# Three row squares moved from ScalarE to VectorE, and the first loads regrouped into four pieces

## The chip, the cores and the metric

The kernel runs on the 8 cores of one Trainium2 chip. Each core has a matrix engine (TensorE, called PE in the profile), a vector engine (VectorE, DVE), a scalar engine (ScalarE, ACT), a general engine (GpSimd, POOL) and a queue engine (SyncE, SP) that issues the loads from memory. All take their instructions in order and wait for one another by semaphores. The metric is the device time of the slowest core, in microseconds (us). Cores exchange nothing while they run, so the slowest core's own chain of work is the time.

## The reference, cut to what matters

One layer of an encoder over 1024 rows of 1024 numbers: a token mixer (gated linear attention beside spatial gating), cross-attention into 256 memory rows, and a SwiGLU feed-forward, each between root-mean-square norms. What the change touches is the first norm and the key and gate columns of the first projection:

```python
def rmsnorm(x, g):
    xf = x.astype(jnp.float32)
    y = xf * lax.rsqrt(jnp.mean(xf * xf, axis=-1, keepdims=True) + EPS)
    return (y * g.astype(jnp.float32)).astype(x.dtype)

xn = rmsnorm(x, norm_mix_pre[l])
h = xn @ w_in[l]          # keys: 256 columns, low-rank gate: 16 columns, and more
...
u_c = jnp.einsum('bnchk,bnchv->nbhkv', k_dec, vc)   # decayed keys times values, per chunk
state = a[..., None] * state + u                    # a recurrence over all earlier chunks
```

Because of the recurrence a row tile needs the decayed keys of every row tile before it.

## The kernel before, in words

Core c computes the 128 output rows of its own tile. For the recurrence it also works through 7 tiles of rows that lie before its own (zeros where there are none): "tile 0" is its own, tiles 1 to 7 are the earlier ones, the nearest first. Every product in full precision is made of three float32r matmuls: an operand is split into a high part (a copy by ScalarE, tile names with `hi` or `high`) and a low part (raw minus high, by VectorE, names with `lo` or `low`), and TensorE multiplies high by high, low by high and high by low (lines 1181 to 1183).

The first third of the program is a pipeline over steps i = 0, 1, 2, ... In step i, TensorE makes the keys and the gate of tile i (`keys`, 24 matmuls of 272 columns, into `key_bank(i)`), turns and multiplies the gate of tile i-1 (`turn_gate`, `gate`), sums the decays of tile i-2 (`suffix`) and adds the outer product of the decayed keys of tile i-3 with its rows (`outer`, 24 matmuls of 256 columns, from tile 1 on). From step 4 on a step holds both, keys and an outer product. Steps 0 to 3 hold keys alone. For this, in step i:

- ScalarE copies the high part of the next tile's columns (`split_to`, line 580), squares a tile's rows with a sum (`square_tile`, line 564: an ACTIVATE and an ACTIVATION_READ_ACCUMULATOR), takes 1/rms as the exponential of a logarithm (`rstd_log`, line 571, `rstd_exp`, line 575), reads the keys and the gate from PSUM scaled by that (`read_ka`, lines 619 and 621), and does the gate's exponentials (`gate_exp` 627, `gate_ln` 631, `decays` 637).
- VectorE makes the low part of the tile's columns (`columns_lo`, line 887), the low part of the gate (`gate_lo`, line 915), and the gate's elementwise parts (`gate_rows` 924, `gate` 933 and 934, `gate_sum` 942, `kdec` 951 and 954, `kdec_lo` 969).

The order on each engine is written out by hand in the loops `for i in range(1, STEPS)`. Nothing is reordered at run time: an instruction that waits holds everything behind it on its engine. The squares of tiles 1, 2 and 3 stand one step ahead in ScalarE's order, right before the logarithm that uses them (`SQUARED_AHEAD`).

All loads go through SP's one queue, in the order of the program: own columns (half), the norm columns, key weights (half), own columns (second half), key weights (second half), then for tile 1 its columns, the own rows (`res`), tile 2's columns, the gate weights (`wg_raw`), the rows of tile 1, the columns of tile 3, the rows of tile 2, and so on in turn, 512 KB each. Slab s of the program holds tile s+1: columns in its first half (`slab_landed`), rows in its second (`rows_landed`). While PE has nothing yet, ten float32 matmuls on constants keep it busy (line 1358).

Of the kernel before, what the change touches and what calls it, by code (L numbers as in the profile page):

```python
# [25 lines left out]
P = 128  # L26
# [19 lines left out]

ORDER = [("x", 7), ("q", 1), ("v", 2), ("sv", 2), ("u", 2), ("g", 2), ("K0", 2), ("wo", 4), ("K1", 2),
# [35 lines left out]
def build(nc, x_tiles, x_own, x_own_t, mem, mem_t, w_ka, columns, weights, w_ffn_c, w_gate, sg_ln_g, sg_ln_b,  # L83
# [14 lines left out]
    SQUARED_AHEAD = (1, 2, 3, TILES - 1)  # L98
# [3 lines left out]
    with ctx:  # L102
# [26 lines left out]
        early = region(KT * KA * 4 * 2 + 2 * KT * KW * 4)  # L129
        wka_raw = place("wka_raw", [P, KT, KA], F32, early)  # L130
        wka_lo = place("wka_lo", [P, KT, KA], F32R, early)
        wka_hi = place("wka_hi", [P, KT, KA], F32R, early + KT * KA * 4)
        kxT_hi = place("kxT_hi", [P, KT, KW], F32R, early + KT * KA * 8)
        kxT_lo = place("kxT_lo", [P, KT, KW], F32R, early + KT * KA * 8 + KT * KW * 4)
# [10 lines left out]
        actT_at = region(4 * K)  # L145
        actT_raw = place("actT_raw", [P, KT, P], F32, actT_at)
        actT_lo = place("actT_lo", [P, KT, P], F32R, actT_at)
# [60 lines left out]
        wg_raw = place("wg_raw", [P, KW], F32, own_at + 8 * K)  # L208
# [6 lines left out]
        VECTORS = [("mem", KT), ("mix", KT), ("x", KT), ("ffn", KT), ("onorm", HEADS), ("bsp", HEADS)]  # L215
        cols = sbuf("cols", [P, sum(w for _, w in VECTORS)])
# [55 lines left out]
        cols_landed, own_landed = sem("cols_landed"), sem("own_landed")  # L272
        ownT_landed = [sem(f"ownT_landed{h}") for h in range(2)]
        wka_landed = [sem(f"wka_landed{h}") for h in range(2)]
# [5 lines left out]
        own_hi_ready, own_lo_ready = sem("own_hi_ready"), sem("own_lo_ready")  # L280
        squared, log_ready, rstd_ready = sem("squared"), sem("log_ready"), sem("rstd_ready")
# [31 lines left out]


# [67 lines left out]
        def _(sp):  # L382
# [161 lines left out]
        def _(act):  # L544
# [8 lines left out]
            def square_tile(i):  # L553

                if i == 0:
                    act.wait_ge(own_landed, 16)
                    rows = res[:, :]
                else:
                    act.wait_ge(rows_landed[i - 1], 16)
                    rows = raw_of(i - 1)[:, D:2 * D]  # L560
                    act.wait_ge(squared, i)
# [5 lines left out]
            def rstd_log(i):  # L567
                act.wait_ge(squared, i + 1)
# [106 lines left out]
            for h in range(2):  # L675
                ks = slice(h * KT // 2, (h + 1) * KT // 2)
                act.wait_ge(ownT_landed[h], 16)
                nc.scalar.activation(actT_hi[:, ks, :], actT_raw[:, ks, :], ACT.Copy).then_inc(own_hi_ready, 1)
                if h == 0:
                    act.wait_ge(cols_landed, 16)  # L680
                act.wait_ge(wka_landed[h], 16)
                for k in range(h * KT // 2, (h + 1) * KT // 2):
# [15 lines left out]
            for i in range(1, STEPS):  # L698
# [17 lines left out]
                if 2 <= i < TILES and i not in SQUARED_AHEAD:  # L716
                    square_tile(i)
# [873 lines left out]
```

## Time and profile before

| | us |
|---|---|
| median of the two runs shown | 305.26 |
| the two runs | 299.87 and 310.65 |
| the profiled execution | 297.88 |
| its longest span, first to last instruction (core 5) | 296.2 |
| its shortest span (core 7) | 293.9 |

The profiled execution is 1.7 us longer than its longest span; that much lies around the instructions. A row of a timeline is: start, duration (us), engine, line, operation, output <- input, shape, and in brackets how long the engine had sat idle before it and what ended that. Durations of neighbours overlap a little, so the distance from one start to the next is what an instruction takes of its engine. The profile names the engines PE, DVE, ACT, POOL and SP; PEclk is the clock granted to PE, as a share of 2.4 GHz.

### The profile page before, as it was taken

Reading aid. Unit: us, or ns where it says so; the run is one execution under the profiler, and the core shown is the slowest. Engines: PE = TensorE matmul, PEld = TensorE weight load, DVE = VectorE, ACT = ScalarE, POOL = GpSimd, SP = SyncE. Lnnn points to the kernel's source line nnn. Section 1 sums busy time; section 2 is a strip of 40 time slices with the busy share of each in tenths; the row PEclk is TensorE's granted clock in tenths of the full one; section 3 lists DMA queues with packets and bytes.
Section 4 is the critical chain, followed back from the end, with each engine's and each line's share of the span. In section 5 each row is a group of like instructions: output and inputs, shape, how many; then the busy total and the mean of one; then the engine's idle time right before and its main releaser. Section 6 shows DMA issues by size and latency. Waiting matters only on the chain.

```text
span 296.2 us, 4368 instructions; the slowest of 8 cores (293.9 to 296.2 us)
## 1 busy us (share of the span) xinstructions
PE 280.2 (95%) x1630; PEld 245.6 (83%) x1630; DVE 238.4 (80%) x323; ACT 226.4 (76%) x361; POOL 22.6 (8%) x50
## 2 busy tenths in 40 slices
PE   4589999999999999999999999999999999999991
PEld 4589899888897799899888889868888888888880
DVE  0647887899978999869994875859999989999803
ACT  2699999998969997659765755669999678987500
POOL 3000314231001200020000000020000000000001
PEclk9959999999999999999999999999999999999998
DMA  7999974445899999995999498999999999999102
GB/s 180 306 331 341 330 274 152 142 144 159 179 316 331 342 344 289 326 355 204 301 256 358 152 282 299 319 315 331 355 334 248 348 349 342 343 346 350 56 0 71
DMA packets 13974, 79.94 MB, mean 270 GB/s; under 512 B 1664, under 2 KB 2048, under 8 KB 6656
## 3 DMA queue, kind: packets, MB, share of 16 engines
q1 hardware_dynamic: 13952, 79.65, 82.7%
q8 instruction: 13, 0.21, 0.3%
q14 instruction: 9, 0.07, 0.1%
HBM read 79.12 MB, written 0.52 MB: 269 GB/s over the span
## 4 chain that ended last, share of the span: by engine, by line
PE 68%; DVE 8%; ACT 4%; issue 2%; POOL 0%; POOLq 0%; DVEq 0%; ACTq 0%
PE ps L1181 22%; PE ps L1182 22%; PE ps L1183 22%; DVE low L889 4%; PE ps L1344 3%; ACT high L582 1%; DVE low L887 1%; DVE memT_lo L962 1%; DVE res L984 1%; ACT junk L660 0%; ACT L776 0%; ACT sq_junk L564 0%; DVE mix L1080 0%; DVE kd_lo L969 0%; ACT state L768 0%
## 5 line engine op out<-in xcount | busy, mean ns | idle before, releaser
L889 DVE SCALAR_TENSOR_TENSOR low<-raw,cols,high 128x512 fp32r<-128x512 f32 (+3 forms) x80 | 71.7, 956 | 6.6 <-ACT high L582 6.5
L1181 PE MATMUL ps<-high,actT_hi 128*128 128x512 f32 (+1 forms) x184 | 70.1, 381 | 0.2 <-DVE low L889 0.2
L887 DVE TENSOR_TENSOR low<-raw,high 128x1024 fp32r<-128x1024 f32 x56 | 66.4, 1226 | 4.6 <-ACT high L580 4.5
L1182 PE MATMUL ps<-high,actT_lo 128*128 128x512 f32 (+1 forms) x184 | 69.2, 376 | 0.0
L582 ACT ACTIVATE high<-raw,cols 128x512 fp32r<-128x512 f32 (+3 forms) x80 | 64.8, 884 | 4.0 <-PE ps L1183 2.8
L580 ACT ACTIVATE high<-raw 128x1024 fp32r<-128x1024 f32 x56 | 56.4, 1052 | 10.7 <-DMA raw<-in_weights 10.6
L1183 PE MATMUL ps<-low,actT_hi 128*128 128x512 f32 (+1 forms) x144 | 54.4, 378 | 0.0
L1181 PEld LDWEIGHTS ps<-high,actT_hi 128*128 128x128 f32 x184 | 34.6, 188 | 7.0 <-issue 0.6
L1182 PEld LDWEIGHTS ps<-high,actT_lo 128*128 128x128 f32 x184 | 34.6, 188 | 5.9
L1183 PEld LDWEIGHTS ps<-low,actT_hi 128*128 128x128 f32 x144 | 27.0, 188 | 5.2
L889 DVE SCALAR_TENSOR_TENSOR low_extra<-raw_extra,cols,high 128x1024 fp32r<-128x1024 f32 (+1 forms) x20 | 22.3, 1171 | 0.3 <-ACT high L582 0.3
L582 ACT ACTIVATE high<-raw_extra,cols 128x1024 fp32r<-128x1024 f32 (+1 forms) x20 | 20.1, 1059 | 1.4 <-PE ps L1183 1.3
L1181 PE MATMUL ps<-wka_hi,high 128*128 128x272 f32 x56 | 18.2, 325 | 0.7 <-DVE low L887 0.7
L1181 PE MATMUL ps<-memT_hi,high 128*128 128x256 f32 x64 | 18.4, 287 | 0.3 <-DVE low L887 0.3
L1183 PE MATMUL ps<-memT_lo,high 128*128 128x256 f32 x64 | 18.1, 283 | 0.0
L1182 PE MATMUL ps<-memT_hi,low 128*128 128x256 f32 x64 | 18.1, 283 | 0.0
L1181 PE MATMUL ps<-kd_hi,high 128*128 128x256 f32 x56 | 17.4, 311 | 0.6 <-DVE kd_lo L969 0.5
L1182 PE MATMUL ps<-wka_hi,low 128*128 128x272 f32 x56 | 17.2, 308 | 0.0
L1181 PE MATMUL ps<-high,hT_hi 128*128 128x512 f32 x44 | 17.2, 392 | 0.0
L1183 PE MATMUL ps<-wka_lo,high 128*128 128x272 f32 x56 | 17.2, 308 | 0.0
L1182 PE MATMUL ps<-high,hT_lo 128*128 128x512 f32 x44 | 17.1, 389 | 0.0
L1183 PE MATMUL ps<-kd_lo,high 128*128 128x256 f32 x56 | 15.8, 282 | 0.0
(209 smaller groups left out, 565.1 us busy)
## 6 DMA issues: line engine op xcount, KB each, us to landing
raw<-in_weights SPq DMA_DIRECT2D x46, 1024.0 KB, 10.5
raw_extra<-in_weights SPq DMA_DIRECT2D x10, 1024.0 KB, 10.5
raw<-in_x_tiles SPq DMA_DIRECT2D x14, 512.0 KB, 16.3
raw_extra<-in_w_ffn_c SPq DMA_DIRECT2D x4, 768.0 KB, 11.7
raw<-in_w_ffn_c SPq DMA_DIRECT2D x4, 768.0 KB, 13.1
wka_raw<-in_w_ka SPq DMA_DIRECT2D x2, 544.0 KB, 7.7
mem_raw<-in_mem SPq DMA_DIRECT2D x1, 1024.0 KB, 20.0
memT_raw<-in_mem_t SPq DMA_DIRECT2D x1, 1024.0 KB, 21.7
```

Of the source, the lines that this page charges most:

```text
L580: ins = nc.scalar.activation(hi_of(s)[:, cs], raw_of(s)[:, cs], ACT.Copy)
L582: ins = nc.scalar.activation(hi_of(s)[:, cs], raw_of(s)[:, cs], ACT.Copy, scale=g)
L887: ins = nc.vector.tensor_tensor(lo_of(s)[:, cs], raw_of(s)[:, cs], hi, ALU.subtract)
L889: ins = nc.vector.scalar_tensor_tensor(out=lo_of(s)[:, cs], in0=raw_of(s)[:, cs], scalar=g, in1=hi, op0=ALU.mult, op1=ALU.subtract)
L962: nc.vector.scalar_tensor_tensor(out=memT_lo[:, k, :], in0=memT_raw[:, k, :], scalar=col["mem"][:, k:k + 1], in1=memT_hi[:, k, :].bitcast( ...
L984: nc.vector.scalar_tensor_tensor(out=res[:, qs], in0=ybuf[:, qs], scalar=rstd_y[:, n:n + 1], in1=res[:, qs], op0=ALU.mult, op1=ALU.add).th ...
L1181: nc.tensor.matmul(dst, fh, mh, start=first, stop=False, skip_group_check=True)
L1182: nc.tensor.matmul(dst, fl, mh, start=False, stop=False, skip_group_check=True)
L1183: return nc.tensor.matmul(dst, fh, ml, start=False, stop=last, skip_group_check=True)
L1344: ins = nc.tensor.transpose(ps[:, TBANK[name][part], k * P:(k + 1) * P], src[:, (first + k) * P:(first + k + 1) * P], ident[:, :])
```

## The change

What it does:

- The squares of tiles 1, 2 and 3 leave ScalarE. VectorE multiplies the tile's rows by themselves and sums them (`tensor_tensor_reduce`), and raises a semaphore of its own, `dve_squared`, on which ScalarE's logarithm waits. The squares of tile 0 and of tiles 4 to 7 stay on ScalarE.
- The own columns, the key weights and the norm columns come as four loads, each with two of the eight 128-row slices of both operands (420 KB with the norm columns, then 400 KB three times), in place of five loads. ScalarE and VectorE split each piece as it comes.
- Tile 1's columns come in two halves, and are split and multiplied in halves.
- `read_ka(0)` stands ahead of the split of tile 2's columns on ScalarE.
- Six matmuls on constants at the start in place of ten.

```diff
+    PIECES = 4
+    PIECE = 2 * (P + KA)
...
-    SQUARED_AHEAD = (1, 2, 3, TILES - 1)
+    NEXT_NORMS = (1, 2, 3, TILES - 1)
+    DVE_SQUARES = 3
...
-            for h in range(2):
-                ks = slice(h * KT // 2, (h + 1) * KT // 2)
-                sp.dma_start(actT_raw[:, ks, :], x_own_t[h].rearrange("p (k n) -> p k n", n=P)).then_inc(
-                    ownT_landed[h], 16)
-                if h == 0:
-                    sp.dma_start(cols[:, :], columns).then_inc(cols_landed, 16)
-                sp.dma_start(wka_raw[:, ks, :], w_ka[h].rearrange("p (k n) -> p k n", n=KA)).then_inc(
-                    wka_landed[h], 16)
-            slab(0)
+            first = NCOLS + PIECE
+            sp.dma_start(open_raw[:, 0:first], opening[0:P * first].rearrange("(p n) -> p n", n=first)).then_inc(
+                open_landed[0], 16)
+            for n in range(1, PIECES):
+                a = NCOLS + n * PIECE
+                o = P * a
+                sp.dma_start(open_raw[:, a:a + PIECE], opening[o:o + P * PIECE].rearrange("(p n) -> p n", n=PIECE)).then_inc(
+                    open_landed[n], 16)
+            sp.dma_start(raw_of(0)[:, 0:D // 2], x_tiles[0, 0, :, 0:D // 2]).then_inc(first_landed, 16)
+            sp.dma_start(raw_of(0)[:, D // 2:D], x_tiles[0, 0, :, D // 2:D]).then_inc(slab_landed[0], 16)
             sp.dma_start(res[:, :], x_own).then_inc(own_landed, 16)
...
             def rstd_log(i):
-                act.wait_ge(squared, i + 1)
+                if 1 <= i <= DVE_SQUARES:
+                    act.wait_ge(dve_squared, i)
+                else:
+                    act.wait_ge(squared, squares_of_act(i))
...
             square_tile(0)
             rstd_log(0)
             rstd_exp(0)
+            read_ka(0)
             split_to(1)
-            read_ka(0)
 
             act.wait_ge(gate_landed, 16)
             nc.scalar.activation(wg[:, :], wg_raw[:, :], ACT.Copy).then_inc(wg_hi_ready, 1)
-            square_tile(1)
             rstd_log(1)
             rstd_exp(1)
...
-                if i + 1 in SQUARED_AHEAD:
-                    square_tile(i + 1)
+                if i + 1 in NEXT_NORMS:
+                    if i + 1 > DVE_SQUARES:
+                        square_tile(i + 1)
                     rstd_log(i + 1)
                     rstd_exp(i + 1)
...
+            def square_tile(i):
+
+                dve.wait_ge(rows_landed[i - 1], 16)
+                if i > 1:
+                    dve.wait_ge(dve_squared, i - 1)
+                rows = raw_of(i - 1)[:, D:2 * D]
+                nc.vector.tensor_tensor_reduce(junk[:, :], rows, rows, 1.0 / D, 0.0, ALU.mult, ALU.add,
+                                               ss[:, i:i + 1]).then_inc(dve_squared, 1)
...
             gate_lo(0)
             columns_lo(1)
 
@@ -1011,6 +1048,7 @@
             lo_rows = slice(GATE_PASS[1], GATE_PASS[2])
             nc.vector.tensor_tensor(wg[lo_rows, :], wg_raw[lo_rows, :], wg[lo_rows, :].bitcast(F32),
                                     ALU.subtract).then_inc(wg_ready, 1)
+            square_tile(1)
             for i in range(1, STEPS):
...
                 if i == 2:
                     columns_lo(3)
+                if i < DVE_SQUARES:
+                    square_tile(i + 1)
...
-            for _ in range(10):
+            for _ in range(6):
                 nc.tensor.matmul(ps[:, 7, KW:KW + P], later[:, :], ident[:, :], start=True, stop=True)
```

ScalarE's order before, from the square of the own rows (`res`) to the split of the third x tile; in the words in brackets `own_landed`, `slab_landed` and `rows_landed` are loads, `squared` and `log_ready` ScalarE's own steps, `ka_done` TensorE's keys:

```order
L564 ACTIVATE sq_junk,ss<-res 128x1024 [waits own_landed]
L571 ACTIVATE ln_ss<-ss,eps 128x1 [waits consts_done,squared]
L575 ACTIVATE rstd<-ln_ss 128x1 [waits log_ready]
L580 ACTIVATE high<-raw 128x1024 [waits slab_landed1]
L619 ACTIVATE a_rows<-ps,rstd 128x2x16 [waits rstd_ready,ka_done]
L621 ACTIVATE k_sb<-ps,rstd 128x256
L694 ACTIVATE wg<-wg_raw 128x256 [waits gate_landed]
L564 ACTIVATE sq_junk,ss<-raw 128x1024 [waits squared,rows_landed0]
L571 ACTIVATE ln_ss<-ss,eps 128x1 [waits squared]
L575 ACTIVATE rstd<-ln_ss 128x1 [waits log_ready]
L580 ACTIVATE high<-raw 128x1024 [waits slab_landed2]
```

And the same stretch with the change (line numbers are those of the changed file):

```order
L584 ACTIVATE sq_junk,ss<-res 128x1024 [waits own_landed]
L594 ACTIVATE ln_ss<-ss,eps 128x1 [waits consts_done,squared]
L598 ACTIVATE rstd<-ln_ss 128x1 [waits log_ready]
L642 ACTIVATE a_rows<-ps,rstd 128x2x16 [waits rstd_ready,ka_done]
L644 ACTIVATE k_sb<-ps,rstd 128x256
L603 ACTIVATE high<-raw 128x1024 [waits slab_landed1]
L717 ACTIVATE wg<-wg_raw 128x256 [waits gate_landed]
L594 ACTIVATE ln_ss<-ss,eps 128x1 [waits dve_squared]
L598 ACTIVATE rstd<-ln_ss 128x1 [waits log_ready]
L603 ACTIVATE high<-raw 128x1024 [waits slab_landed2]
```

The reading of tile 0's keys moved ahead of a split; the square between `wg` and the logarithm is gone, and the logarithm waits for VectorE.

VectorE's order with the change, from the low part of tile 2's columns to the third square (`ISA` is the new instruction, each time followed by a second one that writes the sum):

```order
L910 TENSOR_TENSOR low<-raw,high 128x1024 [waits xT_hi_ready]
L1049 TENSOR_TENSOR wg<-wg_raw,wg 32x256 [waits wg_hi_ready]
L1028 ISA junk,ss<-raw 128x1024 [waits rows_landed0]
L1028 ISA ss 128x1
L947 CAST aT<-ps 128x128 [waits a_turned]
L910 TENSOR_TENSOR low<-raw,high 128x1024 [waits xT_hi_ready]
L956 TENSOR_SCALAR zm<-ps 128x256 [waits z_done]
L957 SCALAR_TENSOR_TENSOR za<-zm,ps 128x256 [waits dve_own]
L938 SCALAR_TENSOR_TENSOR a_rows<-ps,rstd,a_rows 128x16 [waits ka_read,a_read]
L1028 ISA junk,ss<-raw 128x1024 [waits dve_squared,rows_landed1]
L1028 ISA ss 128x1
```

Before, the same rows stand there without the four `ISA` rows. Each square comes behind the low part of the tile's columns and, from the second on, behind the gate's low part.

## Rows read from the trace of the kernel before

**Rows 1.** The page: busy time of each engine, its share of the span, instructions.

```profile
PE 280.2 (95%) x1630; PEld 245.6 (83%) x1630; DVE 238.4 (80%) x323; ACT 226.4 (76%) x361; POOL 22.6 (8%) x50
```

**Rows 2.** Spans and mean granted clock, cores 1 and 5.

```profile
core 1: 295.5 us, clock 0.999
...
core 5: 296.2 us, clock 0.985
```

**Rows 3.** Timeline of PE on core 1: keys of tiles 1 and 2, first outer product, last matmul.

```profile
15.60 0.39 PE L1181 MATMUL ps<-wka_hi,high 128*128 128x272 f32 x1 [1.47 <-DVE low L887]
...
20.10 0.39 PE L1181 MATMUL ps<-wka_hi,high 128*128 128x272 f32 x1 [0.80 <-DVE low L887]
...
33.08 0.39 PE L1181 MATMUL ps<-kd_hi,high 128*128 128x256 f32 x1 [0.23 <-DVE kd_lo L969]
...
289.06 0.39 PE L1183 MATMUL ps<-low_extra,hT_hi 128*128 128x512 f32 x1
```

**Rows 4.** Timeline of core 5: square of the own rows, first outer product, last matmul.

```profile
14.89 1.06 ACT L564 ACTIVATE sq_junk<-res 128x1024 f32<-128x1024 f32 x1 [0.41 <-DMA res<-in_x_own]
...
33.76 0.39 PE L1181 MATMUL ps<-kd_hi,high 128*128 128x256 f32 x1 [0.23 <-DVE kd_lo L969]
...
289.62 0.39 PE L1183 MATMUL ps<-low_extra,hT_hi 128*128 128x512 f32 x1
```

**Rows 5.** Timeline of ACT on core 1, from the own rows to the first decays.

```profile
15.37 1.06 ACT L564 ACTIVATE sq_junk<-res 128x1024 f32<-128x1024 f32 x1 [1.08 <-DMA res<-in_x_own]
...
16.88 0.20 ACT L575 ACTIVATE rstd<-ln_ss 128x1 f32<-128x1 f32 x1
...
17.94 0.27 ACT L619 ACTIVATE a_rows<-ps,rstd 128x32 fp32r<-128x32 f32 x1
...
18.46 0.41 ACT L694 ACTIVATE wg<-wg_raw 128x256 fp32r<-128x256 f32 x1
18.77 1.05 ACT L564 ACTIVATE sq_junk<-raw 128x1024 f32<-128x1024 f32 x1
...
19.94 0.29 ACT L571 ACTIVATE ln_ss<-ss,eps 128x1 f32<-128x1 f32 x1
...
20.38 1.05 ACT L580 ACTIVATE high<-raw 128x1024 fp32r<-128x1024 f32 x1
...
23.51 0.42 ACT L627 ACTIVATE za<-za 128x256 f32<-128x256 f32 x1
...
24.28 1.04 ACT L580 ACTIVATE high<-raw 128x1024 fp32r<-128x1024 f32 x1
...
27.37 0.37 ACT L637 ACTIVATE e_sb<-ps 128x256 f32<-128x256 f32 x1
```

**Rows 6.** Stretches: PE, PEld, DVE, ACT, POOL busy, clock, DMA share, GB/s; core 1, then 5.

```profile
20.00:25.00 5.00, 4.73 (x36) 4.51 (x37) 3.60 (x9) 4.87 (x12) 0.00 (x0) 1.00 1.02 362
...
15.00:21.00 6.00, 5.25 (x24) 5.21 (x24) 2.51 (x4) 5.85 (x13) 0.00 (x0) 0.50 1.00 319
```

**Rows 7.** The own rows' load on core 1, issued at 3.58: us to landing.

```profile
DMA to landing us min/median/max: 11.8/11.8/11.8
```

**Rows 8.** Timeline of DVE on core 1, same stretch.

```profile
18.68 0.23 DVE L915 SCALAR_TENSOR_TENSOR a_rows<-ps,rstd,a_rows 128x16 fp32r<-128x16 f32 x1 [3.13 <-ACT k_sb L621]
18.83 1.21 DVE L887 TENSOR_TENSOR low<-raw,high 128x1024 fp32r<-128x1024 f32 x1
20.07 0.41 DVE L1012 TENSOR_TENSOR wg<-wg_raw,wg 32x256 fp32r<-32x256 f32 x1
...
21.46 1.23 DVE L887 TENSOR_TENSOR low<-raw,high 128x1024 fp32r<-128x1024 f32 x1 [0.64 <-ACT high L580]
22.60 0.42 DVE L933 TENSOR_SCALAR zm<-ps 128x256 f32<-128x256 f32 x1
...
23.39 0.23 DVE L915 SCALAR_TENSOR_TENSOR a_rows<-ps,rstd,a_rows 128x16 fp32r<-128x16 f32 x1
```

**Rows 9.** Groups by shape: a wide VectorE instruction with two f32 SBUF operands, mean ns.

```profile
L889 DVE SCALAR_TENSOR_TENSOR low<-raw,cols,high 128x1024 fp32r<-128x1024 f32 x32 | 39.0, 1279 | 5.3 <-ACT high L582 5.3
```

More of the change, by code:

```diff
@@ L44 @@
 EXTRA = 4
+VECTORS = [("mem", 8), ("mix", 8), ("x", 8), ("ffn", 8), ("onorm", HEADS), ("bsp", HEADS)]
+NCOLS = sum(w for _, w in VECTORS)
+PIECES = 4
+PIECE = 2 * (P + KA)
 ORDER = [("x", 7), ("q", 1), ("v", 2), ("sv", 2), ("u", 2), ("g", 2), ("K0", 2), ("wo", 4), ("K1", 2),
@@ L80, in width, with build @@
     return 2 * HC if SLABS[s][0] == "C" else SW
-def build(nc, x_tiles, x_own, x_own_t, mem, mem_t, w_ka, columns, weights, w_ffn_c, w_gate, sg_ln_g, sg_ln_b,
+def build(nc, x_tiles, x_own, opening, mem, mem_t, weights, w_ffn_c, w_gate, sg_ln_g, sg_ln_b,
           w_spatial, norm_mix_post, norm_x_post, norm_ffn_post, out):
@@ L126, in build @@
         high = sbuf("high", [P, NH, SW], F32R)
[L129 to L134, printed above, removed]
+        cols_at = region(NCOLS * 4)
+        early = region(32 * K)
+        assert early == cols_at + NCOLS * 4
+        open_raw = place("open_raw", [P, NCOLS + PIECES * PIECE], F32, cols_at)
+        cols = open_raw
+        wka_lo = place("wka_lo", [P, KT, KA], F32R, early + PIECES * PIECE * 4)
+        wka_hi = place("wka_hi", [P, KT, KA], F32R, early + PIECES * PIECE * 4 + KT * KA * 4)
+        kxT_hi = place("kxT_hi", [P, KT, KW], F32R, early)
+        kxT_lo = place("kxT_lo", [P, KT, KW], F32R, early + KT * KW * 4)
         keyT_hi = place("keyT_hi", [P, KT, MT * P], F32R, early)
@@ L207, in build @@
         inchunk = sbuf("inchunk", [P, 2])
-        wg_raw = place("wg_raw", [P, KW], F32, own_at + 8 * K)
+        wg_raw = place("wg_raw", [P, KW], F32, own_at + 6 * K)
         wg = sbuf("wg", [P, KW], F32R)
@@ L673, in _ @@
                                                                act_func_set_id=EXP_LN_TABLES))
[L675 to L682, printed above, removed]
-                    nc.scalar.activation(wka_hi[:, k, :], wka_raw[:, k, :], ACT.Copy,
-                                         scale=col["mix"][:, k:k + 1]).then_inc(wka_hi_ready, 1)
-            split_to(0)
+            for n in range(PIECES):
+                act.wait_ge(open_landed[n], 16)
+                nc.scalar.activation(actT_hi[:, 2 * n:2 * n + 2, :], open_x(n), ACT.Copy).then_inc(own_hi_ready, 1)
+                for k in range(2 * n, 2 * n + 2):
+                    nc.scalar.activation(wka_hi[:, k, :], open_wka(k), ACT.Copy,
+                                         scale=col["mix"][:, k:k + 1]).then_inc(wka_hi_ready, 1)
+            act.wait_ge(first_landed, 16)
+            nc.scalar.activation(hi_of(0)[:, 0:D // 2], raw_of(0)[:, 0:D // 2], ACT.Copy).then_inc(first_hi, 1)
+            act.wait_ge(slab_landed[0], 16)
+            nc.scalar.activation(hi_of(0)[:, D // 2:D], raw_of(0)[:, D // 2:D], ACT.Copy).then_inc(xT_hi_ready, 1)
+            next_slab[0] = 1
             square_tile(0)
@@ L715, in _ @@
                     gate_ln(i - 2)
-                if 2 <= i < TILES and i not in SQUARED_AHEAD:
+                if i > DVE_SQUARES and i < TILES - 1:
                     square_tile(i)
@@ L1568, in turned, with opening @@
         return tile.reshape(P, KT, P).transpose(2, 1, 0).reshape(P, D)
+    w_ka = np.concatenate([k, a], axis=1).reshape(KT, P, KA)
+    def opening(tile):
+        own = tile.reshape(P, KT, P).transpose(1, 2, 0)
+        pieces = [np.concatenate([own[2 * n], own[2 * n + 1], w_ka[2 * n], w_ka[2 * n + 1]], axis=1)
+                  for n in range(PIECES)]
+        pieces[0] = np.concatenate([columns, pieces[0]], axis=1)
+        return np.concatenate([piece.reshape(-1) for piece in pieces])
     tiles = x.reshape(CORES, P, D)
@@ L1578 @@
         maps.append(dict(shared, x_tiles=before, x_own=np.ascontiguousarray(tiles[c]),
-                         x_own_t=np.ascontiguousarray(
-                             turned(tiles[c]).reshape(P, 2, D // 2).transpose(1, 0, 2))))
+                         opening=opening(tiles[c])))
     nc = bacc.Bacc("TRN2", target_bir_lowering=False, num_devices=CORES)
-    names = ["x_tiles", "x_own", "x_own_t", "mem", "mem_t", "w_ka", "columns", "weights", "w_ffn_c", "w_gate",
+    names = ["x_tiles", "x_own", "opening", "mem", "mem_t", "weights", "w_ffn_c", "w_gate",
              "sg_ln_g", "sg_ln_b", "w_spatial", "norm_mix_post", "norm_x_post", "norm_ffn_post"]
```

52 lines of the change are left out of this document (32 added, 20 removed).

## The prediction

> **What bounds the kernel now.** I read the busy shares first. TensorE is busy for 95% of the span [rows 1], so whatever is saved must let it start earlier or close one of its gaps. Next come the spans of the cores: all lie between 293.9 and 296.2 us, and the slowest, core 5, has the lowest mean clock [rows 2]. Then I laid the timelines of the cores side by side at one event, the first outer product, with which the second part of the pipeline begins. On core 1 it starts at 33.08 and the last matmul at 289.06, 255.98 us later [rows 3]; on core 5 at 33.76 and 289.62, 255.86 us later [rows 4]. From that event on, both do the same work in the same time, so a delay or gain there goes one for one into the end: its start plus 262.4 us (295.5 - 33.08) is the span. Everything the change touches lies ahead of it, and the question is when that event comes.
>
> What sets it is read on ScalarE. On core 1 it waits 1.08 us for the own rows, squares them from 15.37 on, and has no gap worth naming from there to the first decays at 27.37 [rows 5]. Those 12.00 us are the chain; the outer product follows 5.71 us after the decays (33.08 - 27.37). VectorE is less full in this stretch, 3.60 of 5 us against ScalarE's 4.87 [rows 6]. That is the bait: moving work from the fuller to the emptier engine looks free. But all these instructions wait in order, and such shares do not show who stands behind whom.
>
> **The opening.** Before the own rows the queue now carries 420 + 3 x 400 + 2 x 256 = 2132 KB in six loads; before it was 256 + 20 + 544 + 256 + 544 + 512 = 2132 KB, also in six. The load engines are full in these stretches (a share of 1.00 to 1.02 [rows 6]). The own rows landed 11.8 us after their issue at 3.58 [rows 7], and I let them land when they did; between cores 1 and 5 that moment differs by half a microsecond (15.37 and 14.89 [rows 4, 5]), which is my bound on it, either way. Smaller pieces and halves of tile 1 let TensorE reach tile 1 earlier, by at most the 1.47 us that it waits ahead of 15.60 [rows 3]. I cost that gain at nothing: tile 2's keys, at 20.10, hang on the square of the own rows through ScalarE's order, and not on tile 1. Four matmuls fewer at the start also lie beside this load.
>
> **Moving `read_ka(0)` ahead of the split.** On core 1 the exponential starts at 16.88 and takes 0.20. The pair of reads then starts at 17.11 (0.03 for the handover) and holds ScalarE for 0.52 (17.94 to 18.46), so the split of tile 2's columns starts at 17.63. It is done 1.05 later, at 18.68, and the copy of the gate weights (0.31, 18.46 to 18.77) leaves ScalarE free at 18.89. VectorE starts the low part of tile 2 at 18.71, against 18.83 before [rows 5, 8]. That is 0.1 us, and it is lost in what follows.
>
> **The three squares.** On ScalarE one cost 1.17 us of the queue (18.77 to 19.94 [rows 5]); three give back 3.51. On VectorE no such instruction is in the trace. The nearest is a wide one with two f32 operands in the same memory, 1.28 us for 1024 elements [rows 9]; the order shows a second instruction that writes the sum, and the smallest of VectorE takes 0.15 of its queue (18.68 to 18.83 [rows 8]). I take 1.43. The lower bound is 1.21, the plain subtraction [rows 8] with a free second part; the upper is twice 1.28 plus 0.15, 2.71, if the sum takes its own pass.
>
> Now the waits, on core 1. The order puts each square behind other work of VectorE, and ScalarE's logarithm, at the head of its order, behind the square:
>
> - First: low part of tile 2 from 18.71, 1.14 (21.46 to 22.60), gate weights 0.41, square 1.43: done 21.69. ScalarE, free since 18.89, takes the logarithm at 21.72, so it waited 2.83. Logarithm and exponential take 0.44 (19.94 to 20.38), so the split of tile 3 starts at 22.16; before, 20.38.
> - Second: that split is done at 23.21. VectorE: low part 1.14, the gate's two parts 0.79 (22.60 to 23.39), gate low part 0.15, square 1.43: done 26.75. ScalarE had split (0.95) and read (0.52) until 23.63, and waits 3.15 until 26.78. After 0.44 and the two gate functions (0.77, 23.51 to 24.28) the split of tile 4 starts at 27.99; before, 24.28.
> - Third: the reads come at 28.94 and end 0.63 later, VectorE takes gate low part 0.15, low part 1.14, square 1.43: done 32.32. ScalarE, free at 29.46, waits 2.89 until 32.35, and the first decays start at 32.79; before, 27.37.
>
> So the decays come 5.42 us later. The check: three waits of 8.87 less three squares of 3.51 is 5.36. This is the step on which I stake the forecast: a wait takes the place of each square, and it is more than twice as long, because each square sits between a product of ScalarE's last step and ScalarE's next one. Behind the waiting logarithm stand the splits of tiles 3 and 4 and the first decays, for which TensorE and VectorE then wait too. Nothing of it is won back later, by the constant 255.9 us above.
>
> **The sum.** Core 1: 32.79 + 5.71 + 262.4 = 300.9. Core 5, by its own rows at 14.89: 17.42 later (32.79 - 15.37) the decays, then 5.71 and 262.4: 300.4. Core 5 before lost 1.16 more on the way than core 1 (33.76 - 14.89 against 33.08 - 15.37), with its clock at half from 15 to 21 [rows 6]; with that again it stands at 301.6. The slowest span is thus 300.9 to 301.6, and with the 1.7 us around it 302.6 to 303.3. I forecast 303.0, 5.1 us above the profiled execution's 297.88. That execution is 2.0 below the faster of the two runs shown (299.87) and 7.4 below their median, 305.26, which holds one run of 310.65.
>
> **Rivals.**
>
> - **The relief holds** (not slower). VectorE finds the squares' time beside its other work and ScalarE loses 3.51 us. Half of that at the end, as loads and TensorE's 24 matmuls for each tile come next, is 296.1. For it: VectorE's share. Against: the order, in which the second square cannot start before the gate's low part. It decides at the wait ahead of the second logarithm: below 1.2 us the change gains. Chance 0.09.
> - **The sum costs a second pass.** 2.71 in place of 1.43, three times on the chain: 3.8 more, 306.8. Against: two f32 operands and a scalar ran at 1.28. Chance 0.10. The Trainium skill (Vector Engine (DVE) Microarchitecture Reference, section 7) says that an instruction of the scalar-tensor-tensor shape with two sources that are not bf16 runs at half throughput, as no read port is left for the accumulator; by that the sum would be this rival's. The 1.28 us of rows 9, 0.80 elements a ns, disagrees for one that keeps no sum; no row here has one that does.
> - **TensorE's clock falls in the new waits.** On core 5 the gaps ahead of tile 1 were followed by half clock, 24 matmuls taking 5.25 us [rows 6], about twice their time. The new order has TensorE wait some 2 us in each of three steps. While ScalarE sets the pace this hides. If the clock is low when the outer products begin, one step's 48 matmuls cost about 5 us more, and half of it lies in the way: 2.5 to 5, 305.5 to 308. Chance 0.23. The Trainium skill (TensorE: Matmul & The Clock Gate, section HAM oscillation) says that short bursts between waits for data send the array back to the lower clock at each wait; on cores 1 and 5 the same opening did it on one and not on the other.
> - The pieces land later than the old loads, and with them the own rows: about 1 us. Chance 0.06.
>
> **Numbers.** My case has 0.52. The range is 299.5 to 309: the lower end lies half way from my case to the relief and takes in the cheap square (3 x 0.22 less) and own rows that land half a microsecond early; the upper takes in both dear rivals. About 2%, here 6.0 us or 303.8, can be told from no change. My case lies over it with a third of its chance, 0.17; with the two dear rivals nearly whole and half of the last, slower is 0.49. Faster by over 2% would need more than ScalarE can give, 0.03. The rest, 0.48, is within.
>
> **What would show it.** Waits of ScalarE ahead of lines 594 (the logarithms) on VectorE's line 1028, three of 2.8 to 3.2 us on core 1; the first decays some 17.4 us behind the square of the own rows (12.0 before); the first outer product near 38.5; TensorE's tile 1 earlier, tile 2 unmoved near 20. Wrong if these waits are short, if the square takes another time than 1.43, or if the span after the first outer product is not 262.4.

## The result, and the profile after

The changed kernel takes 305.24 us in its profiled execution, and its median is the same. Against the kernel before it stands at a ratio of **1.0228, interval 1.0194 to 1.0263**: slower by 2.3%, and whether by more than 2% the interval leaves open. Executions in which the cores of a die ran at a lower clock and longer are left out of this and of all later ratios and times (and with them a first execution of experiments 13 and 14); what is left of the kernel before lies from 297.1 to 299.9 us.

The page of the changed kernel (slowest core), the line of busy times that answers to [rows 1], then the spans that answer to [rows 2], with core 6, the slowest now:

```profile
PE 284.3 (94%) x1622; PEld 245.9 (81%) x1622; DVE 241.6 (80%) x332; ACT 223.9 (74%) x358; POOL 21.3 (7%) x50
```

```profile
core 1: 302.6 us, clock 0.996
...
core 6: 303.5 us, clock 0.980
```

The two pages are of different cores, 5 before and 6 now, and core 6 lost some of its clock, as shown below. On core 1 alone PE is busy for 281.0 us, before for 278.6, with fewer instructions (1622 for 1630). A kernel that only waits more would show the same busy time. So there are two losses, not one. Timeline of PE on core 1, which answers to [rows 3]:

```profile
18.13 0.39 PE L1221 MATMUL ps<-wka_hi,high 128*128 128x272 f32 x1 [1.53 <-DVE low L910]
...
23.55 0.33 PE L1265 MATMUL ps<-ident,a_rows 128*128 128x128 f32 x1 [1.61 <-DVE a_rows L938]
...
31.11 0.30 PE L1265 MATMUL ps<-ident,a_rows 128*128 128x128 f32 x1 [1.99 <-ACT decay L663]
...
36.25 0.39 PE L1221 MATMUL ps<-kd_hi,high 128*128 128x256 f32 x1 [0.23 <-DVE kd_lo L992]
...
295.33 0.40 PE L1223 MATMUL ps<-low_extra,hT_hi 128*128 128x512 f32 x1
```

The first outer product comes 3.17 us later than in [rows 3], behind two new waits of PE (1.61 and 1.99 us; before, the first of the two was 0.18 us and the second was not there). But from there to the last matmul it is 259.08 us, where it was 255.98: another 3.10 us, in a part that the change does not touch.

**The first loss** is seen on ScalarE (core 1; answers to [rows 5]), and on VectorE:

```profile
13.41 1.06 ACT L584 ACTIVATE sq_junk<-res 128x1024 f32<-128x1024 f32 x1 [0.52 <-DMA res<-in_x_own]
...
19.83 0.30 ACT L594 ACTIVATE ln_ss<-ss,eps 128x1 f32<-128x1 f32 x1 [2.70 <-DVE ss L1028]
...
24.68 0.29 ACT L594 ACTIVATE ln_ss<-ss,eps 128x1 f32<-128x1 f32 x1 [2.83 <-DVE ss L1028]
...
30.10 0.29 ACT L594 ACTIVATE ln_ss<-ss,eps 128x1 f32<-128x1 f32 x1 [2.65 <-DVE ss L1028]
...
30.53 0.37 ACT L660 ACTIVATE e_sb<-ps 128x256 f32<-128x256 f32 x1
```

```profile
18.55 1.23 DVE L1028 CUSTOM_DVE_ANT_0 junk<-raw 128x1024 f32<-128x1024 f32 x1
19.71 0.08 DVE L1028 DVE_READ_ACCUMULATOR2_ANT ss<- 128x1 f32 x1
```

Three waits on VectorE's sum, 8.18 us together. The first decays come 17.12 us behind the own square; before it was 12.00 on core 1, and 11.99 to 13.16 over the cores. The square and its sum take 1.24 us (18.55 to 19.79).

**On two cores the clock fell as well.** Stretch 30 to 35 us of cores 6 and 1 (columns as in [rows 6]), then core 6's first outer product and last matmul:

```profile
30.00:35.00 5.00, 3.07 (x14) 3.10 (x15) 3.24 (x6) 3.99 (x10) 0.89 (x1) 0.71 1.01 342
...
30.00:35.00 5.00, 3.89 (x29) 3.77 (x29) 3.47 (x10) 4.52 (x12) 0.90 (x1) 1.00 1.02 351
```

```profile
38.73 0.39 PE L1221 MATMUL ps<-kd_hi,high 128*128 128x256 f32 x1 [0.45 <-DVE kd_lo L992]
...
296.83 0.40 PE L1223 MATMUL ps<-low_extra,hT_hi 128*128 128x512 f32 x1
```

A granted clock of 0.71 is a stretch part at 1.2 and part at 2.4 GHz. On core 6 the outer product comes 7.37 us after the decays (31.36), on core 2, with 0.66, 7.38; on the six cores that kept 1.00 it is 5.71 or 5.72, as before. The fall came behind the waits of PE: on core 6 PE waits 1.98 us until 31.93, and the keys' matmuls from 32.41 on start every 0.22 to 0.23 us, where core 1 has 0.12 to 0.13. In experiments 1 and 6 below, which have the same waits, four and two cores show it, at 1.2 to 1.7 us each; in the traces of the other 13 kernels, which do not have the three long waits, no core falls in this stretch. Part of it comes back later: on cores 6 and 2 the way from the outer product to the last matmul is 258.10 and 258.25 us, on the six others 258.84 to 259.20.

**The second loss** sits in every matmul of 512 columns. Two rows of the same phase, before and after (PE, core 1; each the first of a group of three, high by high, high by low, low by high):

```profile
117.78 0.39 PE L1181 MATMUL ps<-high,actT_hi 128*128 128x512 f32 x1
...
123.90 0.39 PE L1181 MATMUL ps<-high,actT_hi 128*128 128x512 f32 x1
```

```profile
118.22 0.40 PE L1221 MATMUL ps<-high,actT_hi 128*128 128x512 f32 x1
...
123.82 0.40 PE L1221 MATMUL ps<-high,actT_hi 128*128 128x512 f32 x1
```

Before, nine groups take 6.12 us, 0.680 each; after, eight take 5.60, 0.700 each. That is 6 to 7 ns more per matmul in these rows, at full clock in both (over all 708 of 512 columns, where PE does not wait, 227.6 ns and 233.3 ns from start to start). Grouped by shape (core 1, count, busy us, mean ns), before and then after:

```profile
L1181 PE MATMUL ps<-high,actT_hi 128*128 128x512 f32 x160 | 63.2, 395 | 0.0
L1182 PE MATMUL ps<-high,actT_lo 128*128 128x512 f32 x160 | 62.4, 390 | 0.0
L1183 PE MATMUL ps<-low,actT_hi 128*128 128x512 f32 x128 | 49.9, 390 | 0.0
L1181 PE MATMUL ps<-memT_hi,high 128*128 128x256 f32 x64 | 18.4, 287 | 0.3 <-DVE low L887 0.3
...
L1182 PE MATMUL ps<-high,hT_lo 128*128 128x512 f32 x44 | 17.1, 389 | 0.0
```

```profile
L1221 PE MATMUL ps<-high,actT_hi 128*128 128x512 f32 x160 | 64.0, 400 | 0.0
L1222 PE MATMUL ps<-high,actT_lo 128*128 128x512 f32 x160 | 63.1, 395 | 0.0
L1223 PE MATMUL ps<-low,actT_hi 128*128 128x512 f32 x128 | 50.7, 396 | 0.0
L1221 PE MATMUL ps<-memT_hi,high 128*128 128x256 f32 x64 | 18.3, 285 | 0.2 <-DVE low L910 0.2
...
L1222 PE MATMUL ps<-high,hT_lo 128*128 128x512 f32 x44 | 17.4, 396 | 0.0
```

The eleven groups of 512 columns sum to some 277 us before and 281 after (these durations overlap); those of 256 columns with memT lose nothing. What the change does alter for them is an address: the norm columns, 160 bytes, now stand ahead of `early`, and every tile behind, among them all weights of these matmuls (actT, hT, memT), moved. The tiles that are streamed against them, `raw`, `low` and `high`, did not.

### The profile page after: what moved, and what is told of

Read it like the earlier page. It is cut to its first block, busy times and chain, and to the rows that moved or that the text cites. A ratio compares the mean times of both kernels' runs of the same rounds, so it can differ in the third digit from the quotient of the medians.

```text
span 303.5 us, 4356 instructions; the slowest of 8 cores (301.4 to 303.5 us)
## 1 busy us (share of the span) xinstructions
PE 284.3 (94%) x1622; PEld 245.9 (81%) x1622; DVE 241.6 (80%) x332; ACT 223.9 (74%) x358; POOL 21.3 (7%) x50
## 4 chain that ended last, share of the span: by engine, by line
PE 76%; DVE 10%; ACT 5%; DMA 3%; issue 3%; SPq 1%; POOL 0%; POOLq 0%; DVEq 0%; ACTq 0%
PE ps L1221 24%; PE ps L1222 24%; PE ps L1223 24%; DVE low L912 4%; DMA res<-in_x_own 3%; PE ps L1387 2%; DVE low L910 2%; ACT high L605 1%; DVE junk L1028 1%; ACT high L603 1%; PE ps L1300 1%; DVE res L1007 1%; DVE kd_lo L992 1%; DVE memT_lo L985 1%; ACT junk L683 0%
## 5 line engine op out<-in xcount | busy, mean ns | idle before, releaser
L912 DVE SCALAR_TENSOR_TENSOR low<-raw,open_raw,high 128x512 fp32r<-128x512 f32 (+3 forms) x80 | 71.7, 957 | 7.3 <-ACT high L605 7.3
L1221 PE MATMUL ps<-high,actT_hi 128*128 128x512 f32 (+1 forms) x184 | 70.9, 385 | 0.2 <-DVE low L912 0.2
L1222 PE MATMUL ps<-high,actT_lo 128*128 128x512 f32 (+1 forms) x184 | 70.0, 380 | 0.0
L605 ACT ACTIVATE high<-raw,open_raw 128x512 fp32r<-128x512 f32 (+3 forms) x80 | 65.2, 884 | 5.1 <-PE ps L1223 3.5
L910 DVE TENSOR_TENSOR low<-raw,high 128x1024 fp32r<-128x1024 f32 x55 | 64.8, 1219 | 4.0 <-ACT high L603 3.6
L603 ACT ACTIVATE high<-raw 128x1024 fp32r<-128x1024 f32 x55 | 55.3, 1052 | 7.4 <-DMA raw<-in_weights 5.4
L912 DVE SCALAR_TENSOR_TENSOR low_extra<-raw_extra,open_raw,high 128x1024 fp32r<-128x1024 f32 (+1 forms) x20 | 22.4, 1172 | 0.5 <-ACT high L605 0.3
L605 ACT ACTIVATE high<-raw_extra,open_raw 128x1024 fp32r<-128x1024 f32 (+1 forms) x20 | 20.1, 1058 | 1.5 <-PE ps L1223 1.5
```

Of the source, the lines that this page charges most:

```text
L603: ins = nc.scalar.activation(hi_of(s)[:, cs], raw_of(s)[:, cs], ACT.Copy)
L605: ins = nc.scalar.activation(hi_of(s)[:, cs], raw_of(s)[:, cs], ACT.Copy, scale=g)
L910: ins = nc.vector.tensor_tensor(lo_of(s)[:, cs], raw_of(s)[:, cs], hi, ALU.subtract)
L912: ins = nc.vector.scalar_tensor_tensor(out=lo_of(s)[:, cs], in0=raw_of(s)[:, cs], scalar=g, in1=hi, op0=ALU.mult, op1=ALU.subtract)
L1221: nc.tensor.matmul(dst, fh, mh, start=first, stop=False, skip_group_check=True)
L1222: nc.tensor.matmul(dst, fl, mh, start=False, stop=False, skip_group_check=True)
```

## The experiments

All were compared with the kernel before on the same chip. "Offset" is how far the weights moved against the streamed slabs, beyond whole steps of 256 bytes. The last two columns are of core 1's trace, in us.

| kernel | offset | ratio to before | first outer product | from it to the last matmul |
|---|---|---|---|---|
| before | 0 | | 33.08 | 255.98 |
| changed kernel | 160 | 1.0228 [1.0194, 1.0263] | 36.25 | 259.08 |
| 1 changed, former addresses | 0 | 1.0137 [1.0098, 1.0177] | 36.12 | 256.09 |
| 2 before, 32 bytes | 32 | 1.0094 [1.0072, 1.0116] | 33.33 | 258.45 |
| 3 new opening alone | 0 | 1.0007 [0.9989, 1.0025] | 32.27 | 255.72 |
| 4 logarithms at point of use | 0 | 1.0030 [1.0006, 1.0053] | 34.13 | 257.34 |
| 5 third square earlier | 0 | 1.0008 [0.9996, 1.0019] | 32.34 | 257.40 |
| 6 changed, 32 bytes | 192 | 1.0192 [1.0175, 1.0209] | 36.77 | 256.93 |
| 7 before, actT by 32 | 32 and 128 | 1.0090 [1.0071, 1.0109] | 34.20 | 258.92 |
| 8 two squares on VectorE | 0 | 1.0014 [0.9998, 1.0030] | 32.41 | 257.03 |
| 9 before, 512 bytes | 0 | 0.9997 [0.9979, 1.0016] | 32.46 | 255.77 |
| 10 before, 128 bytes | 128 | 1.0069 [1.0047, 1.0090] | 32.33 | 258.10 |
| 11 before, 256 bytes | 0 | 1.0001 [0.9987, 1.0014] | 33.46 | 255.73 |
| 12 before, slabs moved too | 0 | 0.9997 [0.9982, 1.0013] | 32.60 | 255.75 |
| 13 no squares | 0 | 0.9969 [0.9952, 0.9987] | 31.23 | 255.70 |
| 14 before, actT_lo alone by 32 | 32 for one | 1.0074 [1.0051, 1.0097] | 32.34 | 257.83 |

### 1 and 2: is it the addresses?

```diff
+        pos[0] += 864
         cols_at = region(NCOLS * 4)
```

> The changed kernel with 864 unused bytes ahead of the norm columns in the on-chip memory, so that the own columns' two parts and every tile behind them stand at their former addresses (multiples of 128 bytes; the change put them 32 bytes past one). Layout theory: the 512-column matmuls, 0.2275 us from start to start before and 0.2333 after, come back to 0.2275; from the first outer product to the last matmul falls from 259.1 to about 256 us on core 1, and the time from 305.2 to about 302 (ratio to the kernel before 1.013). Rival, that the new order or the particular execution made the second part slower: 259 us and 305 stay (1.023).

In the kernel before (2):

```diff
+        pos[0] += 32
         early = region(KT * KA * 4 * 2 + 2 * KT * KW * 4)
```

> The kernel before with 32 unused bytes behind the high parts, so that every tile behind them moves by 32 bytes, and nothing else. Layout theory: first outer product to last matmul grows from 255.9 to about 259 us, the time from 297.8 to about 301 (ratio 1.011), and the 512-column matmuls take 0.233 us from start to start. Rival: no change (1.000).

Both came as the layout theory said: 302.4 us and 300.8. The 864 bytes take 2.8 us off the changed kernel, and 32 bytes cost the kernel before 2.8 us (0.94% of 298) with no other edit. So the second loss is one of addresses; the new order of work has no part in it.

### 3: the opening without the squares

```diff
-    DVE_SQUARES = 3
+    DVE_SQUARES = 0
...
+            square_tile(1)
             rstd_log(1)
```

(on top of 1; VectorE's `square_tile(1)` is dropped, and ScalarE's later `square_tile(i)` keeps to tiles 4 and up)

> The changed kernel with its tiles at their former addresses (as in the run with 864 unused bytes) and the three squares back on ScalarE at their old places: the new opening alone. If the waits behind VectorE's squares cost what the prediction says, they are gone here: no wait ahead of the logarithms, the first outer product of core 1 between 32 and 33.5 us, the time 297 to 298.5 (ratio 0.997 to 1.002). Rival, that the opening itself costs (pieces that land late, a clock that falls): first outer product after 34.5, time over 300.

Tile 1's logarithm on ScalarE and the first outer product, core 1:

```profile
18.90 0.29 ACT L595 ACTIVATE ln_ss<-ss,eps 128x1 f32<-128x1 f32 x1
...
32.27 0.39 PE L1222 MATMUL ps<-kd_hi,high 128*128 128x256 f32 x1
```

No wait ahead of the logarithms, 298.36 us: no change. With equal addresses, 3 against 1 is the price of the squares on VectorE: 302.44 less 298.36, 4.1 us. The opening is worth nothing that these runs can tell, in either direction (ratio 0.9989 to 1.0025).

### 4, 5 and 8: squares on VectorE without the waits

```diff
-            rstd_log(1)
-            rstd_exp(1)
             for i in range(1, STEPS):
...
+                if 1 <= i <= DVE_SQUARES:
+                    rstd_log(i)
+                    rstd_exp(i)
                 if i < TILES:
                     read_ka(i)
```

> The changed kernel with its tiles at their former addresses, VectorE's squares where the change puts them, and ScalarE's logarithm and exponential of tiles 1 to 3 moved behind the split of the next tile's columns, right ahead of the read of the keys that uses them. If the loss lies in who stands behind the waiting logarithm, and not in the squares on VectorE, the three waits of 8.2 us in sum fall below 1.5, the first decays come at 25 to 27 us on core 1 (30.5 in the changed kernel, 27.4 before), the first outer product at 30.5 to 33, and the time is 294.5 to 297.5 (ratio 0.989 to 0.999). Rival, that VectorE has no room and the wait only moves to another instruction: first outer product at 34.5 or later, time 300 or more.

It came at 299.18 us: 3.3 under 1, so most of the loss lay in who stood behind the waiting logarithm. But it did not pass the kernel before, and it missed the 294.5 to 297.5 of its expectation. ScalarE and VectorE of 4, then PE's first outer product, core 1:

```profile
19.86 1.06 ACT L604 ACTIVATE high<-raw 128x1024 fp32r<-128x1024 f32 x1 [1.61 <-DMA raw<-in_x_tiles]
20.95 0.29 ACT L595 ACTIVATE ln_ss<-ss,eps 128x1 f32<-128x1 f32 x1
...
26.73 0.39 ACT L661 ACTIVATE e_sb<-ps 128x256 f32<-128x256 f32 x1 [0.69 <-PE ps L1295]
```

```profile
28.04 1.22 DVE L1029 CUSTOM_DVE_ANT_0 junk<-raw 128x1024 f32<-128x1024 f32 x1
29.19 0.08 DVE L1029 DVE_READ_ACCUMULATOR2_ANT ss<- 128x1 f32 x1
29.19 0.95 DVE L975 TENSOR_TENSOR kdec_own<-k_sb,e_sb 128x256 f32<-128x256 f32 x1
```

```profile
34.13 0.39 PE L1222 MATMUL ps<-kd_hi,high 128*128 128x256 f32 x1 [0.23 <-DVE kd_lo L993]
```

On core 1 the waits ahead of the logarithms are gone (the longest on any core is 1.02 us, on core 7) and the decays come 12.19 us behind the own square (14.54) in place of 17.1, but the outer product now comes 7.40 behind them: the third square stands ahead of the own tile's decayed keys on VectorE. The wait had moved. Two edits aimed at that, one each on top of 4:

```diff
-                if i < DVE_SQUARES:
-                    square_tile(i + 1)
+                if i == 1:
+                    square_tile(2)
...  (5: right behind gate_sum)
+                if i == 2:
+                    square_tile(3)
```

> As the run with the logarithms at their point of use, with VectorE's third square put right behind the first sum of decays (step 2, where VectorE was idle for about 1 us ahead of the gate), no longer ahead of the own tile's decayed keys. There the outer product came 7.4 to 7.5 us behind the first decays, where 5.7 is usual. If it was the third square that stood in the way, this falls to about 6.3 and the first outer product comes about 1.1 us earlier, at 31.7 to 33 us over the cores (32.8 to 34.1 there); the time is 297.5 to 298.5, no better than before if loads of the later stage then set the end. Rival, that ScalarE's two splits set it: 7.4 stays and the time is 299.3.

```diff
-    DVE_SQUARES = 3
+    DVE_SQUARES = 2
...
-                if i > DVE_SQUARES and i < TILES - 1:
+                if i > 3 and i < TILES - 1:
```

> As the run with the logarithms at their point of use, but only tiles 1 and 2 are squared on VectorE; tile 3's square, logarithm and exponential are on ScalarE again, at their place before the change. VectorE loses 1.2 us of work between the first decays and the outer product, ScalarE gains 1.2 us ahead of the first decays. If VectorE sets that stretch, the outer product comes at about 32 to 33 us (32.8 to 34.1 with three), time 297.5 to 298.5; if ScalarE does, it stays at 33 or comes later, time 299 or more.

In 5 the outer product comes 6.92 behind the decays on seven cores of eight, not 6.3, at 32.2 to 33.2 over the cores, and the time is 298.40; in 8 it is 5.71, 32.4 to 33.2, and 298.70, a little above the forecast. VectorE did set that stretch. Both end where the kernel before does.

Part of the gain is given back late. In 4, cores 1, 2 and 4 need 257.3 to 257.7 us behind the first outer product, the others 255.7 to 256.5. On core 1 the difference is seen in a wait of PE near 172 us (waits, 150 to 200 us), and in one of ScalarE for a load of weights ahead of it, which in the kernel before is 2.82 us at 159.21:

```profile
PE ps L1388 <- DVE probs L1177: 1.1, 1, 1.1
```

```profile
161.61 2.01 ACT L604 ACTIVATE high<-raw 128x1024 fp32r<-128x1024 f32 x2 [3.87 <-DMA raw<-in_weights]
```

That loads set the pace there is read from these rows and was not tried by itself.

### 13: was there anything to win?

```diff
-            square_tile(1)
...
-                if i < DVE_SQUARES:
-                    square_tile(i + 1)
...
+                j = i
                 if 1 <= i <= DVE_SQUARES:
-                    act.wait_ge(dve_squared, i)
+                    j = 0
+                    act.wait_ge(squared, 1)
...  (and the logarithm reads ss[:, j:j + 1])
```

> The changed kernel with its tiles at their former addresses and with no square of tiles 1 to 3 on any engine: their logarithms read the own tile's sum (so the norms of these three tiles are left out), and nothing waits for VectorE there. It is the most that moving the squares could give. If the path to the first outer product runs through ScalarE's squares, as the prediction took it, 3.5 us of ScalarE's queue are gone: first decays 8.5 to 10 us behind the own square (12 to 13 before), first outer product at 29 to 31 us, time 294 to 296.5 (0.988 to 0.995). If loads or TensorE stand next behind it, the first outer product comes little before 32 or the gain is given back in waits for loads behind it, and the time is 297.5 to 298.5.

297.37 us, 0.31% under the kernel before: at the edge of the second case of the expectation (297.5 to 298.5), not the path through the squares. ScalarE's three rows that wait, and the first outer product, core 1:

```profile
19.05 1.06 ACT L606 ACTIVATE high<-raw 128x1024 fp32r<-128x1024 f32 x1 [1.17 <-DMA raw<-in_x_tiles]
...
22.19 0.42 ACT L653 ACTIVATE za<-za 128x256 f32<-128x256 f32 x1 [1.13 <-DVE za L960]
...
25.14 0.39 ACT L663 ACTIVATE e_sb<-ps 128x256 f32<-128x256 f32 x1 [0.17 <-PE ps L1294]
```

```profile
31.23 0.39 PE L1221 MATMUL ps<-kd_hi,high 128*128 128x256 f32 x1
```

With 3.5 us of work gone, ScalarE waits 1.17 for tile 3's columns and 1.13 for the gate of VectorE. Before, the same copy started at 20.38 with no wait [rows 5]: load and gate stood close behind ScalarE's own work. Over the cores the first outer product comes at 31.2 to 32.5, before at 31.7 to 33.8, some 0.9 earlier in the mean. The time is 1.0 us under that of 3, which does all three squares on ScalarE (298.36 less 297.37). With the rest of this order as it is, that is all the three squares could give.

### 6, 7, 9 to 12 and 14: which distance?

6 is the changed kernel with `pos[0] += 32` in place of 1's 864. 7 is the kernel before:

```diff
+        pos[0] += 32
         actT_at = region(4 * K)
...
         actT_hi = sbuf("actT_hi", [P, KT, P], F32R)
+        pos[0] += 96
```

> The changed kernel with 32 unused bytes ahead of the norm columns: the tiles behind stand 64 bytes past a multiple of 128, where the changed kernel has them 32 past one. If a multiple of 64 is enough, the 512-column matmuls take 0.2275 us from start to start and the time is about 302.5 (ratio 1.014), as with the former addresses; if it must be a multiple of 128, they stay at 0.2333 and the time at 305 (1.023).

> The kernel before with only the two parts of the own columns' tiles (actT_hi, actT_lo) moved by 32 bytes; 96 unused bytes behind them leave all other tiles where they were. These two are weights of some 480 matmuls of 512 columns. If the address of the weights is what counts, those matmuls take 5 to 6 ns more from start to start, the ones with hT or memT as weights stay as before, and the time is 297.9 + 2.6 = 300.5 (ratio 1.009). Rival, that the address of another tile counts (the stationary state, the residual, the memory): no change, 297.9.

6 fell between its two forecasts (303.78 us; its 512-column matmuls start every 230.0 to 231.4 ns over the cores), so no rule of multiples of 64 or 128 holds. 7 was slower by what was forecast, but that is luck, as it came another way: the 32 and 96 bytes do not leave the tiles behind them where they were, as the expectation says, but move them by 128, and the matmuls with hT and memT (second and third of a group) took 394 to 395 ns too, not the 389 and 390 of before. So the address by itself was the wrong thing to look at. Four pads on the kernel before, at the place of 2 with 512, 128 and 256 bytes, and at the very start with 32, put distance against address:

> The kernel before with 512 unused bytes behind the high parts: every tile behind them, among them all weights of the 512-column matmuls, moves by 512 bytes, and the slabs that are streamed stay. The run that moved actT by 32 and the tiles behind it by 128 slowed the matmuls with hT and memT as weights too, so a rule on multiples of 128 does not hold. Theory of the distance: what counts is how far the weights stand from the streamed slab, up to whole steps of some size of at most 512 bytes; then 512 changes nothing: 255.9 us from the first outer product to the last matmul, time 298 (1.000). Rival, that any move from the addresses before costs it: 259 us and 301 (1.010).

> The same with 128 bytes. Theory of the distance with steps of 256 or 512: slower, 258.5 to 259.3 us from the first outer product to the last matmul, time 301 (1.010), as hT and memT showed when they moved by 128. Rule of multiples of 128: no change, 255.9 and 298.

> The same with 256 bytes. It tells the step: no change (255.9 us, 298) if it is 256, slower (258 to 259 us, 301) if it is 512.

> The kernel before with 32 unused bytes ahead of everything, so that the streamed slabs move as well and all distances between tiles stay as they were. Theory of the distance: no change (255.9 us, 298, ratio 1.000). Theory of the address itself (32 bytes past a multiple of 128 is slow): 258.5 to 259 us, time 301 (1.010).

512 and 256 cost nothing, 128 costs 2.1 us on core 1, and 32 ahead of everything, which leaves all distances as they were, costs nothing. All four go the way of the theory of the distance, with a step of 256 bytes; at 128 the cost is a little under the forecast (258.10 against 258.5 to 259.3 us). One row does not fit a rule on each matmul's own two operands: `low_extra`, a slab that moved together with the weights. The 37 matmuls that stream it start every 227.5 ns before, but 232.0 in 2 and 232.6 in 6 (mean of the cores); in 10 it is 228.0. They run between matmuls whose slabs did not move, and whether that is the reason was not tried. Last, one set of weights alone (on top of before):

```diff
+        pos[0] += 32
         actT_at = region(4 * K)
+        pos[0] += 224
```

> The kernel before with only the low part of the own columns' tile (actT_lo) moved by 32 bytes; 224 unused bytes behind it put every other tile 256 bytes on, a distance that cost nothing. Of the three matmuls of a group (high by actT_hi, high by actT_lo, low by actT_hi) one has these weights. If it is the weights' distance from the slab that costs, only a part of the 512-column matmuls takes longer, about a third: 256.5 to 257 us from the first outer product to the last matmul, time 299 (1.003), and the matmuls with hT and memT keep the durations before (389 to 391 ns, and 395). Which row of the group grows tells whether the matmul that runs while the weights are loaded is held up, or the one that uses them. Rival, that weights do not matter and another tile of that region does: 255.7 us, 298.

Groups by shape of 14, core 1:

```profile
L1183 PE MATMUL ps<-high,actT_hi 128*128 128x512 f32 x160 | 64.3, 402 | 0.0
L1184 PE MATMUL ps<-high,actT_lo 128*128 128x512 f32 x160 | 62.5, 390 | 0.0
L1185 PE MATMUL ps<-low,actT_hi 128*128 128x512 f32 x128 | 50.6, 395 | 0.0
...
L1184 PE MATMUL ps<-high,hT_lo 128*128 128x512 f32 x44 | 17.1, 389 | 0.0
```

The groups without these weights keep their times, so it is the weights. The cost was 1.9 us, about twice the third that was forecast: the matmul that runs ahead of the moved weights grew by 7 ns, the one that uses them by none, the one that follows by 5 (the ends of matmuls are modelled; from start to start the three take 236.9, 229.2 and 232.5 ns, before 228.2, 228.1 and 227.0). Why that is so inside the chip stays open.

## Why the prediction was wrong, step by step

- **The step that failed is "Nothing of it is won back later, by the constant 255.9 us above"**: the sum took the time behind the first outer product as fixed, 262.4 us to the end of the span. It is 266.3 on core 1 (302.6 - 36.25); 3.1 of the difference lies ahead of the last matmul, the rest behind it, where all traces spread from 6.4 to 7.4 us. The part that the change leaves alone was taken to keep its time, but the change moved its tiles. That term stood at nothing, and no rival had it; runs 1 and 2 price it at 2.8 us each. The other half of the sentence failed too: on the two cores whose clock fell, 0.6 to 1.1 us were won back, and at the former addresses the time behind the outer product still reaches 257.3 to 257.7 us on three cores of 4.
- **The waits**: the mechanism was right and stands in the trace at the places named. Three waits of 2.70, 2.83 and 2.65 against 2.83, 3.15 and 2.89; the decays 17.12 us behind the own square against 17.42. The mis-sized term is the square: 1.24, not 1.43. Against what the cores had before (11.99 to 13.16), that is 4.0 to 5.1 us; I took 5.4 from core 1, which had one of the shortest. The 1.16 us more that I gave core 5 for its low clock ahead of 21 us was worth nothing: core 6 has 0.66 from 15 to 20 us and core 4 the same from 20 to 25, and all eight cores need 17.09 to 17.12.
- **Own rows "land when they did"**: wrong for core 1, where their square starts at 13.41 against 15.37; over the cores it is 13.08 to 14.42 against 13.68 to 15.37. My bound of half a microsecond was too narrow for the latest core: with the old order of loads the same core starts anywhere from 13.62 to 15.12 in the traces of 2, 7, 9 to 12 and 14. This is also why tile 2's keys start at 18.13 and not near 20: behind the own square that is 4.72 us, before it was 4.73.
- **The clock**: the rival happened, on two cores of eight, one of them the slowest. Its price at the outer product was 1.66 us (7.37 against 5.71), below the 2.5 to 5 that I gave it, and part of that came back. The Trainium skill (TensorE: Matmul & The Clock Gate, section HAM oscillation) has bursts between waits send the array back to the lower clock each time; here two cores show it (0.66 and 0.71) and six with the same waits keep 1.00 in that stretch.
- **The second pass** fell: 1.23 us for the multiply with its sum, as much as the plain subtraction's 1.21 to 1.23 [rows 8]. By the Trainium skill's rule (Vector Engine (DVE) Microarchitecture Reference, section 7) it would take twice that, if the instruction, which the trace names CUSTOM_DVE_ANT_0, has the shape that the rule speaks of; this trace shows no halving.
- **The relief**: 13 shows that even free squares give 0.31%, 0.9 us; I had 1.8 for it. "No gap worth naming" on ScalarE was read as "ScalarE alone sets the pace"; the next waits, for a load and for the gate, stood close behind.
- **The opening at nothing**: right, by 3.

Core 6's span against the 300.9 that I worked out for core 1: own rows -1.11 (14.26 against 15.37), the way to the decays -0.32, the clock +1.66, the second part +2.12 (258.10 against 255.98: the layout's cost less what came back of the clock's), the tail +0.23 (6.67 against 6.44). Together 303.5. The forecast was 2.2 us low. It is luck that it came this near: two costs that were not in my case, the layout and the clock, are partly paid by earlier own rows, and room in the range for two dear rivals was used by a cost that neither of them names.

Of the 7 us in all, layout makes some 2.8, the squares on VectorE 4.1 (with the clock that falls in their waits), and the opening next to nothing (0.07%).

## What to carry to other kernels

Before moving work to an engine with slack, ask who will wait for it in order, and take the work away altogether once, to see what there is to win; here it was 0.3%. When tiles are regrouped, compare addresses too: a part that nobody edited can change its speed, and busy time that grows with no more instructions is the sign. A "constant" read from one kernel is one only as long as the tiles in it keep their distances.

## What the runs showed of the hardware

- Matmuls of 512 columns start every 0.227 to 0.228 us when their weights stand at the offset before or whole steps of 256 bytes from it, and later when they stand otherwise: every 0.233 us at 32 and 160 bytes, 0.232 at 128, 0.230 to 0.231 at 192 (core 1, means where PE does not wait). Moving weights and slabs together costs nothing (12). The Trainium skill (TensorE: Matmul & The Clock Gate, section Back-to-back issue gap) has weight load and matmul set the spacing together; that these rows move with the weights' address alone agrees. In the matmuls of 256 columns with memT, where the slab gives the weights, no such cost is seen (287 ns before, 285 after).
- A multiply with a sum over 1024 f32 elements costs VectorE 1.14 to 1.16 us to the next start, and the sum's readout lasts 0.08.
